# A gate block moved ahead, and probabilities times input computed as three fp32r products of halves

**Profile.** The page is one execution under the profiler, slowest core; times in us unless marked ns, Lnnn a source line. Parts: engine busy times, 40 slices in busy tenths (PEclk is TensorE's granted clock), DMA queues, the critical chain, the costliest instruction groups (busy, mean ns, idle before and its releaser), DMA issues.

```text
span 865.5 us, 7775 instructions; the slowest of 8 cores (858.6 to 865.5 us)
## 1 busy us (share of the span) xinstructions
PE 713.6 (82%) x3398; PEld 349.8 (40%) x3398; DVE 133.8 (15%) x238; ACT 119.6 (14%) x199; POOL 8.4 (1%) x18
## 2 busy tenths in 40 slices
PE   6999999999999999999999666666666666666665
PEld 5776676665455565577433111111111122111111
DVE  3766112111112221411110000000000000000001
ACT  4642111111122322300300000000000000001000
POOL 1000000000000000000000000000000000000000
PEclk8999999999999999999999999999999999999999
DMA  8937999998799999999999999999999999999995
GB/s 248 336 117 239 325 309 326 302 302 284 230 345 344 295 330 340 346 347 320 314 331 345 345 335 342 345 347 326 347 345 345 328 344 346 345 326 349 346 344 189
DMA packets 39569, 274.07 MB, mean 317 GB/s; under 512 B 4643, under 2 KB 4643, under 8 KB 7408
## 3 DMA queue, kind: packets, MB, share of 16 engines
q1 hardware_dynamic: 38304, 269.56, 92.6%
q0 software_dynamic: 1232, 4.01, 1.8%
HBM read 272.98 MB, written 0.58 MB: 316 GB/s over the span
## 4 chain that ended last, share of the span: by engine, by line
PE 50%; DMA 47%; SPq 1%; DVE 1%; ACT 1%; issue 1%; DVEq 0%
DMA raw<-in_stream 45%; PE ob L747 17%; PE acc L698 13%; PE acc L895 5%; PE acc L790 4%; DMA x_t<-in_x_turned 2%; PE acc L804 2%; PE ob L777 2%; PE ob L762 2%; PE misc L948 1%; PE ob L882 1%; PE tw L919 1%; PE tw L934 0%; SPq L611 0%; PE tw L859 0%
## 5 line engine op out<-in xcount | busy, mean ns | idle before, releaser
L747 PE MATMUL ob<-raw,h_t 128*64 128x512 f32 (+1 forms) x768 | 171.0, 572 | 89.1 <-DMA raw<-in_stream 89.1
L747 PEld LDWEIGHTS ob<-raw,h_t 128*64 128x64 f32 x768 | 49.3, 137 | 206.5 <-DMA raw<-in_stream 128.4
L747 PE MATMUL ob<-raw,f_t 128*64 128x512 f32 x352 | 87.4, 615 | 46.4 <-DMA raw<-in_stream 45.1
L747 PE MATMUL ob<-raw,x_own 128*64 128x512 f32 x384 | 87.2, 598 | 0.0
L747 PEld LDWEIGHTS ob<-raw,f_t 128*64 128x64 f32 x352 | 21.5, 137 | 111.3 <-DMA raw<-in_stream 83.6
L698 PE MATMUL acc<-h_hi,w_lo 128*128 128x512 f32 x128 | 51.8, 404 | 5.9 <-DVE h_lo L1207 5.9
L698 PE MATMUL acc<-h_lo,w_hi 128*128 128x512 f32 x128 | 50.6, 395 | 0.0
L698 PE MATMUL acc<-h_hi,w_hi 128*128 128x512 f32 x128 | 50.4, 394 | 0.0
L747 PEld LDWEIGHTS ob<-raw,x_own 128*64 128x64 f32 x384 | 25.6, 136 | 46.6 <-issue 46.4
L1429 DVE SCALAR_TENSOR_TENSOR tw_in<-ob,ff_rstd,silu 128x512 f32<-128x512 f32 (+1 forms) x6 | 4.2, 706 | 254.0 <-PE ob L747 254.0
L1200 DVE TENSOR_TENSOR w_lo<-raw,w_hi 128x1024 fp32r<-128x1024 f32 x24 | 28.7, 1219 | 55.9 <-ACT w_hi L987 55.8
(11 more groups left out here) (186 smaller groups left out, 564.9 us busy)
## 6 DMA issues: line engine op xcount, KB each, us to landing
raw<-in_stream SPq DMA_DIRECT2D x248, 1024.0 KB, 31.4
raw<-in_stream SPq DMA_DIRECT2D x8, 512.0 KB, 26.6
x_t<-in_x_turned SPq DMA_DIRECT2D x3, 1024.0 KB, 18.1
bias<-bias_d POOLq DMA_DIRECT2D x4, 512.0 KB, 13.9
x_t<-in_x_turned SPq DMA_DIRECT2D x2, 256.0 KB, 9.8
x_t<-in_x_turned SPq DMA_DIRECT2D x1, 512.0 KB, 11.4
x_own<-in_own_turned SPq DMA_DIRECT2D x1, 512.0 KB, 25.9
x<-in_own_pairs POOLq DMA_DIRECT2D x1, 512.0 KB, 9.8
```

What stands on the lines that cost most here:

```text
L747: t = mm(bank[side * OWN:(side + 1) * OWN, 0:wid], left, w[:, c:c + wid], start=kt == 0, stop=kt == KT_OF.get(b[0], KT) - 1)
```

**Old kernel.**

| | before |
|---|---|
| time, median of 2 runs | 868.99 us (868.71 to 869.27) |
| the profiled execution's own time | 867.28 us |
| its span, slowest core (all cores) | 865.5 us (858.6 to 865.5) |
| TensorE busy | 713.6 us (82%) |
| VectorE, ScalarE busy | 133.8 us, 119.6 us |
| chain that ended last | TensorE 50%, DMA 47% |
| the same by line | `raw` from the stream 45%, L747 17%, L698 13%, L895 5%, L790 4% |
| DMA | 274.07 MB, mean 317 GB/s |

**Task.**

```python
h = rms_norm(x, norm_mix_g[l])                      # x: 1 x 512 x 2048
proj = h @ w_in[l]
(q_n, kc, vc, ksl, vsl, kw, vw, g_n, q_d, k_d, v_d, g_m) = jnp.split(proj, SPLIT_POINTS, axis=-1)
...
o_nsa = nsa_mixer(q_n, k_cmp, v_cmp, ksl, vsl, kw, vw, nsa_gates, table_nsa)
# diff_mixer, 4 heads:
a1 = masked_softmax(q1 @ k1.T * scale + bias, mask)
a2 = masked_softmax(q2 @ k2.T * scale + bias, mask)
o_d = (a1 - lam * a2) @ v                           # v = h @ w_v_d
...
g_a, g_b = jnp.split(jax.nn.sigmoid(g_m), 2, axis=-1)
mixed = (g_a * (o_nsa @ w_up_nsa[l]) + g_b * (o_d @ w_up_diff[l])) @ w_out[l]
x = x + mixed
a, b = jnp.split(rms_norm(x, norm_ff_g[l]) @ w_ff_in[l], 2, axis=-1)
x = x + (jax.nn.silu(a) * b) @ w_ff_out[l]
return rms_norm(x, norm_final_g)
```

**Change tried.** Gate block 1 moves from the chunks to the key and value units: 10 halves of own blocks instead of 8 stand before each of the 8 units, and `FILL` gives the chunks 48 halves instead of 64. Its bank changes with it. Probabilities times input are three fp32r products per tile in place of one fp32 product: ScalarE copies the high half of the folded probabilities out of the bank (`a_hi`), VectorE subtracts it to get `a_lo`; likewise, for each 128 x 512 tile of the input in turn, ScalarE writes `px_hi` (two buffers) and VectorE writes the low half over the input in its buffer. The layout of the input in the stream is changed to fit.

```diff
@@ -65,7 +65,7 @@
 
 NSA_AT = 2
 
-FILL = [8] * 4 + [3, 3] + [2] * 5 + [4, 4, 2, 2, 4]
+FILL = [4, 4, 4, 4] + [2] * 6 + [4] + [4, 4, 2, 2, 4]
 
 
 def halves_of(block, first=0, last=None):
@@ -77,15 +77,15 @@
 def sequence():
 
     out = halves_of(("C", 0))
-    own = [h for b in (("Q", 1), ("W1", 0), ("Q", 0), ("G", 0)) for h in halves_of(b)]
+    own = [h for b in (("Q", 1), ("W1", 0), ("Q", 0), ("G", 0), ("G", 1)) for h in halves_of(b)]
     heavy = [halves_of((k, 0), u, u + 1) for k in ("K", "V") for u in range(4)]
-    fill = [8] * 8
+    fill = [10] * 8
     for n, f in enumerate(fill):
         out += own[:f] + heavy[n]
         own = own[f:]
     assert not own
     chunks = [h for f in range(QUARTERS) for h in halves_of(("KD", f))]
-    light = [h for b in [("G", n) for n in range(1, 4)] + [("UN", n) for n in range(2)] for h in halves_of(b)]
+    light = [h for b in [("G", n) for n in range(2, 4)] + [("UN", n) for n in range(2)] for h in halves_of(b)]
     for chunk, f in zip(chunks, FILL):
         out += [chunk] + light[:f]
         light = light[f:]
@@ -140,7 +140,7 @@
             of[b, part] = (2 * b[1] + part) % 2
         elif b[0] == "VD":
             of[b, part] = 2 + b[1]
-        elif b[0] in ("G", "UN") and b != ("G", 0):
+        elif b[0] in ("G", "UN") and b not in (("G", 0), ("G", 1)):
             of[b, part], turn = 4, 1
         else:
             of[b, part], turn = 4 + turn, 1 - turn
@@ -308,7 +308,12 @@
     put(act, CHUNK_AT[NSA_AT + TILES], "sigmoid", 0)
 
     for i in range(8):
-        put(dve, AT[("PX", i // 2), i % 2], "y", i)
+        n = AT[("PX", i // 2), i % 2]
+        put(dve, n, "y", i)
+        at = end + FILL[-1] if i < 1 else AT[("PX", (i - 1) // 2), (i - 1) % 2]
+        for q in (2 * i, 2 * i + 1):
+            put(act, at, "px_hi", q)
+            put(dve, at, "px_lo", q)
     put(act, LAST["VD", 0] + 3, "sigmoid", 1)
 
     for n in range(2):
@@ -356,6 +361,7 @@
     put(act, n, "d_exp", d)
     put(dve, n, "d_scale", d)
     put(pe, fold_at, "d_fold", d)
+    put(act, fold_at, "d_out", d)
     put(dve, fold_at, "d_out", d)
 
 
@@ -402,6 +408,7 @@
         w_hi = [at(f"w_hi{n}", [P, HALF], R_HI + 4 * KB * n, F32R) for n in range(HB)]
         un = [at(f"un{n}", [P, COLS], R_HI + 2 * KB * n) for n in range(2)]
         u_hi = [at(f"u_hi{n}", [P, COLS], R_HI + 4 * KB + 2 * KB * n, F32R) for n in range(2)]
+        px_hi = [at(f"px_hi{n}", [P, COLS], R_HI + 2 * KB * n, F32R) for n in range(2)]
         u_lo = [at(f"u_lo{n}", [P, COLS], R_HI + 8 * KB + 2 * KB * n, F32R) for n in range(2)]
         o_d = at("o_d", [P, 2 * DH, OWN], R_HI)
         x2 = at("x2", [P, 2, COLS], R_HI + 8 * KB)
@@ -414,6 +421,7 @@
         p = [at(f"p{n}", [P, S], R_Z + 4 * KB + 2 * KB * n) for n in range(2)]
         pt = [at(f"pt{n}", [P, NT, P], R_Z + 8 * KB + 2 * KB * n) for n in range(2)]
         m_t = at("m_t", [P, KT, OWN], R_Z + 8 * KB)
+        a_hi = at("a_hi", [P, NT, DH * OWN], R_Z + 8 * KB, F32R)
         f_t = at("f_t", [P, FT, OWN], R_Z)
 
         top = [R_OWN]
@@ -437,7 +445,7 @@
         o_n = at("o_n", [P, NH, OWN], top[0])
         tw_in += [small("tw_in1", [P, COLS])]
         a_place = top[0]
-        a = small("a", [P, NT, DH * OWN])
+        a_lo = small("a_lo", [P, NT, DH * OWN], F32R)
         silu = at("silu", [P, COLS], a_place)
         junk = at("junk", [P, COLS], a_place + 2 * KB)
         c_place = top[0]
@@ -780,14 +790,20 @@
             def rows_of_x(half, b, part):
 
                 bank = ob_of((b, part))
-                if b[1] == 0 and part == 0:
+                i = 2 * b[1] + part
+                if i == 0:
                     pe.wait_ge(a_ready, DH)
-                landed(pe, half)
-                w = raw[SLOT[UNIT_NO[b, 0]]]
+                lo = w_lo[SLOT[UNIT_NO[b, 0]]]
                 for t2 in range(2):
+                    hi = px_hi[t2]
+                    pe.wait_ge(px_lo_ready, 2 * i + t2 + 1)
                     for kt in range(NT):
-                        c = part * HALF + kt * 256 + t2 * P
-                        t = mm(bank[:, t2 * 256:(t2 + 1) * 256], w[:, c:c + P], a[:, kt, :], start=kt == 0, stop=kt == NT - 1)
+                        for step, (w, of_lo, right) in enumerate(((lo, True, a_hi), (hi, False, a_lo), (hi, False, a_hi))):
+                            c = kt * P + (part * HALF + t2 * COLS if of_lo else 0)
+                            t = mm(bank[:, t2 * 256:(t2 + 1) * 256], w[:, c:c + P], right[:, kt, :], start=kt == 0 and step == 0,
+                                   stop=kt == NT - 1 and step == 2)
+                    if t2 == 0:
+                        t.then_inc(px_done, 1)
                 return t
 
             def d_values(half, b, part):
@@ -1070,6 +1086,23 @@
                     act.wait_ge(pt_done, TILES + PAIRS)
                 A(p[d % 2][:, :], z[d % 2][:, :], ACT.Exp, bias=m[:, c], scale=-1.0, accum_out=l[:, c]).then_inc(d_p_exp, 1)
 
+            def d_out_step(d):
+                act.wait_ge(a_done, d + 1)
+                A(a_hi[:, :, d * OWN:(d + 1) * OWN], tw[:, 0:NT * OWN].rearrange("p (k n) -> p k n", k=NT), ACT.Copy).then_inc(a_hi_ready, 1)
+
+            def px_hi_step(q):
+
+                i, t2 = q // 2, q % 2
+                landed(act, AT[("PX", i // 2), i % 2])
+                if i == 0:
+                    act.wait_ge(u_turned, CHUNKS)
+                elif t2 == 0:
+                    act.wait_ge(px_done, i)
+                else:
+                    act.wait_ge(half_done, AT[("PX", (i - 1) // 2), (i - 1) % 2] + 1)
+                c = i % 2 * HALF + t2 * COLS
+                A(px_hi[t2][:, :], raw[SLOT[UNIT_NO[("PX", i // 2), 0]]][:, c:c + COLS], ACT.Copy).then_inc(px_hi_ready, 1)
+
             def exp_step(u):
                 act.wait_ge(z_ready, u + 1)
                 if u >= 2:
@@ -1326,8 +1359,17 @@
                                        op0=ALU.mult, op1=ALU.mult).then_inc(d_p_scaled, 1)
 
             def d_out_step(d):
-                v.wait_ge(a_done, d + 1)
-                V.tensor_copy(a[:, :, d * OWN:(d + 1) * OWN], tw[:, 0:NT * OWN].rearrange("p (k n) -> p k n", k=NT)).then_inc(a_ready, 1)
+                v.wait_ge(a_hi_ready, d + 1)
+                c = slice(d * OWN, (d + 1) * OWN)
+                V.tensor_tensor(a_lo[:, :, c], tw[:, 0:NT * OWN].rearrange("p (k n) -> p k n", k=NT), a_hi[:, :, c].bitcast(F32), ALU.subtract)\
+                    .then_inc(a_ready, 1)
+
+            def px_lo_step(q):
+                i, t2 = q // 2, q % 2
+                slot, c = SLOT[UNIT_NO[("PX", i // 2), 0]], i % 2 * HALF + t2 * COLS
+                v.wait_ge(px_hi_ready, q + 1)
+                V.tensor_tensor(w_lo[slot][:, c:c + COLS], raw[slot][:, c:c + COLS], px_hi[t2][:, :].bitcast(F32), ALU.subtract)\
+                    .then_inc(px_lo_ready, 1)
 
             def z_step(u):
                 j = u // 2
@@ -1510,7 +1552,7 @@
         return w.reshape(P, 2, UNIT).transpose(1, 0, 2)
 
     def rows_of_x(n):
-        w = x[:, n * COLS:(n + 1) * COLS].reshape(NT, P, 2, 256)
+        w = x[:, n * COLS:(n + 1) * COLS].reshape(NT, P, COLS // P, P)
         return [w.transpose(1, 2, 0, 3).reshape(P, UNIT)]
 
     ff, ff_out = a["w_ff_in"][0], a["w_ff_out"][0]
```

More of the change, by code:

```diff
@@ L537, in build @@
         d_chunk_done, d_rooted, d_z_ready = sem("d_chunk_done"), sem("d_rooted"), sem("d_z_ready")
-        d_p_exp, d_p_scaled, a_done, a_ready = sem("d_p_exp"), sem("d_p_scaled"), sem("a_done"), sem("a_ready")
+        d_p_exp, d_p_scaled, a_done = sem("d_p_exp"), sem("d_p_scaled"), sem("a_done")
+        a_hi_ready, a_ready, px_hi_ready, px_lo_ready = sem("a_hi_ready"), sem("a_ready"), sem("px_hi_ready"), sem("px_lo_ready")
+        px_done = sem("px_done")
         scores_done, c_scores_done, z_ready, p_exp, p_scaled = sem("scores_done"), sem("c_scores_done"), sem("z_ready"), sem("p_exp"), sem("p_scaled")
@@ L1168, in _ @@
                      "gates": gates_step, "lambda": lambda_step, "v_out": v_out_step, "copy": copy_step, "W1": w1_step,
-                     "u_copy": u_copy_step, "u_hi": u_hi_step, "d_exp": d_exp_step, "exp": exp_step, "p_turn": p_turn_step,
+                     "u_copy": u_copy_step, "u_hi": u_hi_step, "d_out": d_out_step, "px_hi": px_hi_step, "d_exp": d_exp_step, "exp": exp_step, "p_turn": p_turn_step,
                      "o_out": o_out_step, "sigmoid": sigmoid_step, "d_square": d_square_step, "d_rstd": d_rstd_step,
@@ L1452, in _ @@
                      "k_out": k_out_step, "Q": q_step, "compressed": compressed_step, "G": g_step, "u_lo": u_lo_step,
-                     "d_z": d_z_step, "d_scale": d_scale_step, "d_out": d_out_step, "z": z_step, "scale": scale_step, "y": y_step,
+                     "d_z": d_z_step, "d_scale": d_scale_step, "d_out": d_out_step, "px_lo": px_lo_step, "z": z_step, "scale": scale_step, "y": y_step,
                      "d_ms": d_ms_step, "VD": vd_step, "UN": un_step, "UD": ud_step, "O": o_step, "h2": h2_step,
```

**Forecast.** Bound by TensorE until about 454 us, then by the stream. Products save 6.0 us less 3.0, 1.5 and 1.4, leaving 0 to 1; the stream's lead buys about 1: likeliest 866.5 us, range 858 to 873.

**After the run.** The kernel needs nearly the same time, 0.20% more.

| | before | after |
|---|---|---|
| time, median | 867.97 us (42 runs) | 869.55 us (43 runs) |
| ratio, 95% interval | | 1.0020 (1.0014 to 1.0025) |
| the profiled execution's own time | 867.28 us | 870.02 us |
| its span, slowest core | 865.5 us | 868.2 us |
| TensorE busy | 713.6 us | 709.5 us |

What follows compares the result with a forecast made beforehand.

Steps and rivals of the forecast that it cites:

- Two limits: Whole kernel: TensorE busy without a break until about 454 us while the stream waits for buffers, then almost all stream.
- The gate block's lead: Key and value units: 10 halves per unit put the stream ahead by some units; being ahead sooner buys about 1 us.
- 1 to 3 us had been feared: Gate block's denser stage: with six buffers, TensorE may wait 1 to 3 us.
- A half of three products: Probabilities times input: 24 one-pass matmuls take 2.9 us instead of 3.65, saving 0.75 per half, 6.0 in all.
- all terms together: Probabilities times input: six us saved less 3.0, 1.5 and 1.4 leaves about 0 to 1 us gained.
- The gaps: Between input halves: scaling and low half take about 1.5 us; six gaps of 0.5 remain, and one of 1.5.
- the later start: Before the first half of probabilities times input: the two-step copy and first low half add some 1.4 us.
- the waits and the gaps at a lower clock: TensorE's waits in the denser stage plus gaps at a lower clock exceed the saving: slower, at about 873 us.

**Why the prediction was wrong.**

The forecast was a gain of about 2 us, 866.5 us with a range of 858 to 873; measured were 869.55 us, 0.20% (0.14 to 0.25%) slower than before. The range held it, the direction was wrong. The main cause: near 305 us the weight stream stands before full buffers, and the new order of work has consumed one unit of it fewer there than the old one. Behind 454 us the kernel is bound by the stream, which never makes up a hold. At 345 us the changed kernel had moved 0.76 MB less than the one before, 2.2 us at 341 GB/s, and still 0.75 MB less at 600 us.

- **"Two limits follow each other; the end is the last moment at which the stream is held, plus the bytes left."** Right. What each kernel lacked in bytes at 600 us goes roughly with its time: 0.75 MB (2.2 us) for the whole change, measured 1.7 us; 1.03 MB (3.0 us) for the gate block alone, 2.8 us; 0.78 MB (2.3 us) for the three products alone, 1.5 us; 0.24 MB (0.7 us) for two halves of the fill moved alone, 1.0 us; 0.58 MB (1.7 us) for the gate block with these two halves moved back, 1.2 us. The bytes are of one execution each, against the old kernel's on another chip. But the stream does not wait for buffers all the way to 454 us, as was said with it: from 320 to 405 us its queues were 100% busy, before and after.
- **"The gate block's lead buys about 1 us, as the stream had caught up with its buffers at 408 to 430 us."** This step failed: the gate block with its fill, alone, was 0.32% (0.19 to 0.45%) slower, 2.8 us. The lead came, 5.05 MB at 230 us, and was gone by 305. What was missed is an earlier point at which full buffers hold the stream. Two buffers open when the differential scores of the eighth chunk are done, at 305.5 us in the old kernel, and from 300 to 309 us the queues were 84% busy before and 50% after. Ahead of the ninth chunk the old order has worked off 42 halves of own blocks, the new one, with the 16 of the gate block, 40. So one unit fewer has left its buffer and one fewer has been loaded: 1.05 MB, 3.1 us of stream. TensorE came there only 0.84 us sooner, not the 1.75 us of two halves. It left the key and value units 0.6 us late (227.9 us, less 14.0 for 16 more halves, against 213.3 us, means of the cores), where 1 to 3 us had been feared, and lost 0.3 us more in the thinned chunks. One unit less 0.84 us is 0.76 MB, as measured at 345 us. Two halves alone, moved behind the eleventh chunk in the old kernel, make the same hold (0.49 MB behind at 345 us) and cost 0.12% (0.01 to 0.23%). That this point sets the lag is worked out from six traces and shown by the fill moved alone; no run gave the two halves back ahead of the ninth chunk.
- **"A half of three products takes 2.9 us, and all terms together gain 0 to 1 us in the stretch."** Mis-sized. From the last fold to the last input product the stretch took 37.8 us before and 40.0 us after (means of the cores): a loss of 2.2 us. The gaps (1.5 us, of which a value half hides 1.0) and the later start (1.4 us forecast, 1.3 measured) were right. The halves were not: 3.11 us each rather than 2.9, as successive products start 0.123 us apart instead of 0.12, and the scaling begins only when the last, 0.28 us long, has ended. And the first half took 4.6 to 5.5 us, because behind the pauses ahead of it (1.4 us before the last fold, as in the old kernel, then 1.8 where it had been 0.5) TensorE ran for a while at half its clock, as shows in the timeline of the changed kernel (start us, us, what):

```profile
375.81 0.41 PE L803 MATMUL acc<-a_lo,px_hi 128*128 128x256 f32 x1
376.02 0.41 PE L803 MATMUL acc<-a_hi,px_hi 128*128 128x256 f32 x1
376.23 0.41 PE L803 MATMUL acc<-a_hi,w_lo 128*128 128x256 f32 x1
...
377.50 0.28 PE L803 MATMUL acc<-a_hi,w_lo 128*128 128x256 f32 x1
377.62 0.28 PE L803 MATMUL acc<-a_lo,px_hi 128*128 128x256 f32 x1
377.74 0.28 PE L803 MATMUL acc<-a_hi,px_hi 128*128 128x256 f32 x1
```

  Starts are 0.21 us apart up to 377.3 us and 0.12 afterwards, the two levels of 1.2 and 2.4 GHz. The granted clock of 370 to 380 us was 0.66 to 0.86 on the eight cores, and 0.83 to 1.00 before the change. The old kernel paid for its shorter pauses too, 8.86 us for the first two halves on five of its cores against 7.17 on three; here all eight pay. The Trainium skill, "TensorE: Matmul & The Clock Gate", Part 1, states for back-to-back matmuls a start-to-start time of the columns over 1.2 GHz while the array is cold and the columns over 2.4 GHz plus about 2.5 ns once warm. By an estimate from that page, 256 columns would be 213 and 109 ns; the trace agrees with the first and has 0.12 us for the second, with new weights for each product.
- **"If the waits and the gaps at a lower clock add up past the saving, the time ends slower."** That is what the stretch did, and the three products alone were 0.17% (0.04 to 0.29%) slower: TensorE came out of it late, so buffers opened late, and the queues idled for 13% of 405 to 415 us (mean of the cores; 3% in the old kernel). But the costs do not add up. The two parts alone would make 0.49% (very roughly 0.3 to 0.7, both on one chip), and the whole made 0.20% on another. The traces fit that a stream already behind from the first hold is hardly held again: in the whole change the queues idled for 4% of 405 to 415 us, and the lag stood at 0.76 MB at 345 us and 0.80 at 430, where with the products alone it grew from 0.18 to 0.72 MB. So the 873 us named for that case was not reached.

**What to carry to other kernels.**

Where a stage bound by TensorE is followed by one bound by a prefetched stream, bringing loads forward is worth nothing in itself. List the points at which new buffers open, see in narrow windows of a trace at which of them the queues idle last, and count the units consumed ahead of that one: a wait of the load queue alone does not show it, as loads already issued can cover it. Moving work from before such a point to behind it costs a unit of stream for each unit moved, less TensorE's time for it. Cheaper products save only if the next set of operands is ready when they end: a step of another engine that reads the finished bank and stands ahead of the operand's split turned most of the saving into gaps here. Placing the split ahead of that read, or freeing the operand's buffer sooner, was not tried. And costs of two such parts, measured alone, may hide each other rather than add.

**What the runs showed of the hardware.**

Products of 128x128 weights with 256 columns start 0.123 us apart in fp32r at full clock (3.11 us for 24, less 0.28 for the last), though each loads new weights and the loads are recorded at 0.19 us each: they overlap. The same product in fp32 takes 0.456 us (3.65 for 8) as two instructions; three fp32r products of halves, 0.37 us, are a fifth cheaper on TensorE alone. A pause of 1.4 us and one of 0.5 us around a short product were followed by the lower clock on five of eight cores, 1.4 and 1.8 us on all eight. Chips differ: on one, all eight cores were granted about 0.93 to 0.96 of the clock, and the kernel before took 895.4 us rather than 868 to 871.
